# Another order of the overflow chunks in the expert stage of a two-group decoder step

### What is the reference?

```python
g_logits = x @ w_rg + b_rg                       # 4 groups, top 1
e_logits = (x @ w_re + b_re)[of the chosen group]  # 4 experts in it, top 2
combine = one_hot(expert) * softmax(e_val) * g_gate   # 16 experts
hid = silu(einsum('nd,edf->nef', x, w1)) * einsum('nd,edf->nef', x, w3)
hid = hid * combine[:, :, None]
return einsum('nef,efd->nd', hid, w2)
```

### What was edited?

The table and the two VectorE steps that mirror it are changed. Chunk j of the first eight stands at position 2j, that is at chunk number 4j+1, as before. Chunk j of the last eight stood at chunk number 63-4j, counted from the back; now it stands at 4j-29, counted from the front:

| position n | 0 | 1 | 2 | 3 | 4 | 5 | ... | 12 | 13 | 14 | 15 |
|---|---|---|---|---|---|---|---|---|---|---|---|
| chunk number | 1 | 3 | 5 | 7 | 9 | 11 | ... | 25 | 27 | 29 | 31 |
| j before | 0 | 15 | 1 | 14 | 2 | 13 | ... | 6 | 9 | 7 | 8 |
| j now | 0 | 8 | 1 | 9 | 2 | 10 | ... | 6 | 14 | 7 | 15 |

```diff
-        OVER_AT = [n // 2 if n % 2 == 0 else OVER - 1 - n // 2 for n in range(OVER)]
+        OVER_AT = [n // 2 + OVER // 2 * (n % 2) for n in range(OVER)]
...
             link(tt(r_p1, r_p1, r_q, ALU.add))
-            link(ts(r_p2, r_p1, -4.0, 67.0, ALU.mult, ALU.add))
+            link(ts(r_p2, r_p1, OVER / 2 + 1.0, 2.0 - 2.0 * OVER, ALU.is_ge, ALU.mult))
             link(ts(r_p1, r_p1, 4.0, -3.0, ALU.mult, ALU.add))
-            link(tt(r_p1, r_p1, r_p2, ALU.min))
+            link(tt(r_p1, r_p1, r_p2, ALU.add))
```

### What did one profiled run look like?

One profiled execution on the slowest core, in us unless ns is written; L12 is line 12 of the kernel. 1 busy time (PEld: TensorE's weight loads), 2 busy tenths in 40 slices (PEclk: granted clock), 3 DMA queues, 4 the chain that ended last, 5 costly groups with the idle time before them and its releaser, 6 DMA issues.

```text
span 1410.0 us, 21177 instructions
## 1 busy us (share of the span) xinstructions
PE 1189.2 (84%) x7743; PEld 800.4 (57%) x7743; DVE 444.0 (31%) x1088; ACT 285.3 (20%) x613; POOL 231.5 (16%) x321
## 2 busy tenths in 40 slices
PE   5699999878899999967888788887999479879890
PEld 3477777556577777755555555555735345445440
DVE  4200000364422223323434444433634601111116
ACT  2211100142222222212222222222311011111112
POOL 1000000050011112210000000000000045555540
PEclk9899999998899999997888899997999579989995
DMA  8743333139435411069887888895821479998975
GB/s 300 269 179 123 121 121 109 31 120 326 179 122 211 151 62 62 1 224 308 285 289 240 292 271 268 285 315 192 289 99 45 164 281 379 357 412 323 414 283 195
DMA packets 112838, 306.60 MB, mean 217 GB/s; under 512 B 18966, under 2 KB 33071, under 8 KB 103472
## 3 DMA queue, kind: packets, MB, share of 16 engines
q1 hardware_dynamic: 95600, 251.93, 50.4%
q0 software_dynamic: 16576, 49.10, 9.4%
q10 hardware_dynamic: 576, 4.46, 0.9%
HBM read 304.35 MB, written 45.81 MB: 248 GB/s over the span
## 4 chain that ended last, share of the span: by engine, by line
PE 75%; DVE 10%; issue 6%; DMA 4%; SPq 3%; ACT 2%; POOL 0%; DVEq 0%; POOLq 0%; ACTq 0%
PE psum L930 62%; PE psum L1237 6%; DVE arena L1835 3%; PE psum L1276 2%; PE psum L1501 1%; SPq L550 1%; DMA wring<-in_w_mod 1%; PE psum L1158 1%; DVE wring L1843 1%; DMA oT<-expert_in_rows,arena 1%; DVE xT L2217 1%; PE psum L1526 1%; DVE arena L1843 1%; DVE wring L1835 1%; DVE arena L780 1%
## 5 line engine op out<-in xcount | busy, mean ns | idle before, releaser
L930 PE MATMUL psum<-hT,wring 128*128 128x272 f32 x1216 | 293.1, 400 | 11.4 <-ACT hT L1557 11.4
L930 PEld LDWEIGHTS psum<-hT,wring 128*128 128x128 f32 x1216 | 230.9, 192 | 76.7 <-issue 15.1
L930 PE MATMUL psum<-arena 128*8 128x128 f32 (+6 forms) x1540 | 181.3, 353 | 17.9 <-issue 12.9
L930 PEld LDWEIGHTS psum<-arena 128*8 128x8 f32 (+4 forms) x1540 | 90.6, 114 | 81.6 <-issue 65.7
L930 PE MATMUL psum<-wring,arena 128*8 128x128 f32 (+3 forms) x976 | 108.0, 390 | 6.9 <-DVE wring L1835 3.5
L930 PE MATMUL psum<-hT,arena 128*128 128x272 f32 (+1 forms) x300 | 75.9, 436 | 14.7 <-DMA arena<-in_w_in 8.3
L832 POOL TENSOR_SCALAR wring<-wring,arena 128x384 f32<-128x384 f32 (+6 forms) x32 | 45.6, 1426 | 254.3 <-DVE arena L2091 254.3
L930 PEld LDWEIGHTS psum<-wring,arena 128*8 128x8 f32 (+3 forms) x976 | 49.7, 109 | 58.1 <-issue 52.2
L1237 PE MATMUL psum<-small,arena 128*128 128x128 f32 x392 | 64.2, 319 | 14.9 <-DMA arena<-in_cache_kv 10.3
L780 DVE COPY arena<-psum 128x512 f32<-128x512 f32 x64 | 44.2, 691 | 102.6 <-PE psum L930 55.7
L780 ACT COPY arena<-psum 128x512 f32<-128x512 f32 x64 | 37.4, 585 | 190.7 <-PE psum L1237 105.7
(11 more groups left out here) (243 smaller groups left out, 1349.5 us busy)
## 6 DMA issues: line engine op xcount, KB each, us to landing
arena<-in_cache_kv SPq DMA_DIRECT2D x128, 320.0 KB, 3.5
wring<-in_w_mod SPq DMA_DIRECT2D x10, 2048.0 KB, 11.4
xT<-in_cache_kv SPq DMA_DIRECT2D x64, 320.0 KB, 3.5
wring<-in_cache_kv SPq DMA_DIRECT2D x64, 320.0 KB, 3.6
wring<-in_w SPq DMA_DIRECT2D x20, 1024.0 KB, 9.1
out_dil_sample<-in_cache_dil SPq DMA_DIRECT2D x8, 2044.0 KB, 10.9
arena<-in_w SPq DMA_DIRECT2D x27, 512.0 KB, 10.2
wring<-in_w_in SPq DMA_DIRECT2D x6, 2048.0 KB, 11.3
```

The costliest lines, as they stand in the source:

```text
L930: return T.matmul(out, lhsT, rhs, start=start, stop=stop, **k)
```

### What were the times without the change?

| what | before |
|---|---|
| time, median of 3 runs | 1411.85 us (1404.18 to 1418.79) |
| time of the profiled execution | 1411.65 us |
| its span | 1410.0 us |
| TensorE busy in the span | 1189.2 us (84%) |
| expert stage, TensorE's first transpose to its last matmul | 1146.77 to 1372.8 us |
| bytes of the DMA queues, whole span | 306.60 MB |

### What was expected?

The expert stage was taken as bound by bytes in queue q0, in order, with TensorE waiting when q0 is behind. Front 6.4, middle 0 and tail -0.4 gave +6.0 on 1411.65: 1417.6, stated as 1417, range 1404 to 1429.

### Faster or slower?

Change in run time: +0.46%.

The changed kernel takes 1414.41 us (median of 20 runs, 1402.58 to 1421.56), the kernel before 1407.3 (20 runs, 1403.49 to 1418.79). The ratio is 1.0046, with a 95% interval of 1.0028 to 1.0064: 6.5 us slower, 3.9 to 9.0 (the two medians differ by 7.1). Forecast were +6.0 and 1417.

A forecast was written before the change was run, and what follows sets the result against it.

The forecast's parts named there:

- a sign of being wrong: At outputs(5): a wait staying below 3 us would show the prediction wrong; 8.7 was forecast.
- term 1: At outputs(3): chunk 3's w2 lands at 1173.7, so a wait of 1.4 us, 0.2 by halves.
- term 2: At outputs(5): w2 lands at 1195.0; wait 8.7 instead of 0.70, plus 4.1 clock loss; TensorE 13.5 us late.
- The 45%: q0's share when both queues work: 0.185 of 0.411 MB a us, used to price its loads.
- rival 2: Slower: q0 stays behind and outputs(7) waits 4.6; +13.8, 1425, or 1432 with a wait at outputs(9); chance 0.17.
- the other end of the forecast: Both queues share in halves, q0 at 0.205: 3.2 us after chunk 8, +2.8 in all, 1414.5.
- Term 3: At outputs(7): q1 has some 2.9 MB left, w2 lands at 1211.8, the wait goes: -7.1, leaving 6.4 us.
- Term 4: Middle, positions 4 to 12: as before, taken as 0, with -7 kept for the range.
- Rival 1: Front is paid back: up to 7 idle us of the middle return, 1410.6; chance 0.26.
- Term 5: Tail: the 1.60 at outputs(25) goes, an empty last load adds 1.2 at outputs(31); together -0.4 us.
- Rival 3: Faster: the front costs nothing, the tail returns the waits at 25 and 23 with its clock: 1403; chance 0.08.
- rival 4: The change moves nothing, because at most eight overflow chunks are used: 1411.65; chance 0.03.

The follow-up runs named there:

- the three profiles: Changed kernel, no edit, profiled three times: stages 242.1, 241.2 and 246.7 us; its repeats timed at 1.0034 and 1.0032 against the kernel before.
- the square: Kernel before with chunks 8 and 9 loading no weights (0.9965), or positions 1 and 3 also loading chunk 0's (1.0082), set beside before and changed kernels.
- the second profile of before: Kernel before, no edit, profiled once more: stage 239.1 us against 242.1 in its first profile; that execution took 1404.04 us.
- the two halves of the change: Against the kernel before, overflow chunk 8 alone moved to position 1: 1.0019; overflow chunk 9 alone moved to position 3: 1.0034.
- the ends and w2 first: Kernel before with ten used overflow chunks at positions 0, 1, 2, 5, 7, 9, 11, 13, 14, 15, and over_down ahead of the gather: 1396.55 us, 0.991.

### Why was the prediction right?

Sign, size and range held, and so did the mechanism of the forecast: the stall at the front is larger, moves to other chunks and is partly returned. That the size came out so near is in part luck, as the terms show.

- **What moves.** Ten used chunks, two moved: q0's bytes at the front and tail show it. (Two VectorE steps change, not three.)
- **Terms 1 to 3.** Waits of 1.4, 8.7 and 0 at outputs(3), (5) and (7) were forecast, 10.1 in all, and a delay of 6.4 us after them. Measured: 9.4, 12.0 and 10.2 in all in the three profiles, and 7.2 us of delay at chunk 10. The split came out roughly as forecast in one of three. In the third the wait at outputs(5), 0.27, was below 3 us, which the prediction had named as a sign of being wrong; the delay was the same, so the sign was badly chosen.
- **When w2 lands** is the better test. Put on the times of the profile before by the first gather, outputs(3), (5) and (7) start at 1176.1, 1193.7 and 1210.9 in the first profile of the changed kernel, at 1175.2, 1197.0 and 1212.1 in the second, at 1175.8, 1192.8 and 1210.9 in the third. Forecast were 1173.7, 1195.0 and 1211.8. So chunk 3's w2 came 1.5 to 2.4 us later than term 1 says, and chunk 7's within 1.
- **The clock in term 2** was put too high. In the second profile, the one with the long wait at outputs(5), the next hidden part ends 8.27 us after the 9.17 (1203.77 + 3.67 - 1199.17): 1.9 more than the undisturbed 6.38, where 4.1 was taken. There 1.9 us more of waits and 2.2 less of the clock cancel.
- **The share of q0.** The 45% of the earlier trace rows is a mean of two unlike halves. From 1180 to 1190, and then from 1190 to 1200, the kernel before has:

```profile
q0 software_dynamic: 444, 2.50, 60.7%
q1 hardware_dynamic: 379, 1.66, 40.6%
...
q1 hardware_dynamic: 521, 2.83, 69.6%
q0 software_dynamic: 823, 1.20, 32.6%
```

So q1 did not take over half whenever both were full, as rival 2 says. The changed kernel, from the start of outputs(3) to that of outputs(5), in its three profiles:

```profile
q0 software_dynamic: 900, 3.96, 55.8%
q1 hardware_dynamic: 632, 3.31, 45.9%
...
q1 hardware_dynamic: 841, 4.71, 52.4%
q0 software_dynamic: 954, 4.35, 49.1%
...
q0 software_dynamic: 884, 3.84, 55.8%
q1 hardware_dynamic: 600, 3.19, 45.6%
```

The 3.95 MB of term 2 are there, but q0 had 54, 48 and 55% of both queues' bytes. By the share alone the front should have come out nearer to the other end of the forecast, 3.2 us by halves; that it came to 7.2 is no proof of the 45%. The halves follow for alike loads from the rule of the Trainium skill, "DMA: Bandwidth & Descriptors", section "Queues, rings and completion order", that the engines go round the queues in turn. The measured shares lie on both sides of halves, and the two queues' loads aren't alike here (4.4 and 5.2 KB a packet on the mean in the first of these rows), so these runs don't test that rule.
- **Term 3** gives 2.9 MB of q1 without its working. Between outputs(5) and outputs(7) q1 moved 3.58, 1.91 and 3.91 MB and q0 3.21, 3.21 and 3.55, not 3.95.
- **Term 4.** 0 was taken, -7 kept as a bound. Over chunks 10 to 24 the means are 102.9 before and 100.9 after: -2.0, with a spread of 5.5 between executions of one kernel. Rival 1 happened in part, in some executions.
- **Term 5** is the one that was mis-sized most. -0.4 was forecast; from chunk 24 on the means are 48.0 and 45.5, so -2.5, and the square puts the whole price of the tail's bytes at 5 to 7 us. Two things were wrong: the wait at outputs(25) was 2.36 in the second profile of before, and has a clock loss behind it; and the empty last w2 does not make TensorE wait 1.2 us. In the first profile of the changed kernel it is issued at 1355.36 and outputs(31) starts at 1362.30, late by 0.36 for ScalarE as before: the empty load was in within 6.9 us, not 8.1.
- **The sum** of the profiles is 7.2 - 2.0 - 2.5 = 2.7, that of the timed runs 4.5 to 6.5. The forecast of 6.0 is as near as it is to the latter partly because terms 4 and 5 were both taken too small in size.
- **Rival 2** did not happen as a whole: chunk 10 is 7.2 us late, not 14. But its wait at outputs(7) came, 5.47 in the third profile, with a short one at 5 ahead of it. **Rival 3** did not happen; **rival 4** is refuted by the bytes.

That bytes at the tail cost less than at the front is shown by the change itself. The reason, that q1 brings little there (2.78 MB beside q0's 10.59 in the last 43 us of before), is argued and not tested apart. That q0's order, not the bytes alone, makes the waits is shown by w2 ahead of the gather in the changed kernel. That the sum of the waits is set by bytes, and their split by which load of the two queues goes first, is our reading; no run tests it apart, and the two halves of the change speak against the bytes alone.

### What carries over to other kernels?

When two queues share the DMA engines and one brings data just in time, the same bytes have a price by place: here about 10 us at the start of the stage and 5 at its end, each known to some 5 us, for bytes worth 15. Take a mark that all versions pass, and forecast the delay there; where the waits fall on the way differs from execution to execution. The bytes moved up to the mark are not enough for it: 3.1 MB more at position 1 left the mark where it was, 3.1 MB more at position 3 moved it by 7.5 us. Take the price of a queue's bytes from more than one stretch. And look at what stands ahead of the latest-needed load in its queue, loads that move nothing included, before moving anything.

### Not expected of the hardware

The length of a wait doesn't tell whether TensorE's clock falls. I had put the loss between 1.6 and 3.9 us of waiting. With overflow chunk 9 alone at position 3, outputs(5) waited 3.39 and went on at full speed; with the ends and w2 first, outputs(9) waited 1.96 and went on slowly:

```profile
1188.81 1.94 PE L930 MATMUL psum<-arena 128*64 128x512 f32 x8 [3.39 <-issue]
```

```profile
1213.49 3.55 PE L930 MATMUL psum<-arena 128*64 128x512 f32 x8 [1.96 <-issue]
```

The windows of the 5 us behind each wait have a granted clock of 1.00 and of 0.66:

```profile
1188.80:1193.80 5.00, 4.99 (x39) 2.76 (x41) 0.69 (x1) 0.75 (x2) 3.06 (x6) 1.00 1.02 424
```

```profile
1213.50:1218.50 5.00, 5.00 (x23) 1.99 (x25) 0.69 (x1) 0.74 (x2) 3.60 (x6) 0.66 0.98 408
```

Here 1.00 is the upper level (2.4 GHz) all through, and 0.66 a mean of the upper and the lower (1.2 GHz), with the outputs, 3.55 us in place of 1.94, at the lower. So the clock term of such a sum can be next to nothing, 1.9 us (behind the 9.17) or 4.1 (behind the 6.99), and the length of the wait alone doesn't say which.
